# Emptying turned probabilities before rounding weight pieces, with the pooling matmuls in a bank of their own

## The diff under test

On VectorE and ScalarE the helper that emptied a unit and at once rounded the next weight pieces is cut in two: one empties the unit, one rounds. The rounding now comes after the emptying of turned rows 1 and 3, and on VectorE the rounding that followed a pair's last unit comes after the next pair's first row peaks. Normalising row 2 goes ahead of emptying the second unit. The two pooling matmuls no longer take turns in the banks of the units: each goes into `misc_bank`, the first after the scores of row 0 of pair 3, the second after those of row 2, and their emptying by the two engines is moved to match.

```diff
--- before.py
+++ after.py
@@ -65,10 +65,9 @@
 NPAIR = NH // 2
 FILL = [[("fv", 0), ("fv", 1), ("dq", 0), ("dq", 1)], [("dk", 0), ("dk", 1), ("pu", 0), ("pu", 1)],
         [("dv", 0), ("dv", 1), ("cc", 0), ("ch", 0)], [("cb", 0), ("cc", 1), ("ch", 1), ("cb", 1)]]
-POOL_UNITS = [("pool", 0), ("pool", 1)]
-UNITS = UNITS0 + [u for f in FILL[:-1] for u in f] + POOL_UNITS + FILL[-1]
+UNITS = UNITS0 + [u for f in FILL for u in f]
 NX = 2 * NT
-ON_DVE = ("fv", "dv", "ch", "cb", "pool")
+ON_DVE = ("fv", "dv", "ch", "cb")
 
 
 def unit_engine(n):
@@ -88,13 +87,12 @@
 
 
 
-PIECES = [u for u in UNITS if u[0] != "pool"]
+PIECES = UNITS
 NPIECE = 4
 
 
 
-MIX_ORDER = [0, 1, 6, 7, 2, 4, 5, 3]
-LOW_ORDER = [0, 1, 2, 4, 5, 3]
+MIX_ORDER = [0, 1, 6, 2, 7, 4, 5, 3]
 LATE = 2
 
 
@@ -420,7 +418,7 @@
                                                          sem("norm_ready"))
         turn_full, turn_dve, turn_act = sem("turn_full"), sem("turn_dve"), sem("turn_act")
         head_full = sem("head_full")
-        pads_ready, pool_ready = sem("pads_ready"), sem("pool_ready")
+        pads_ready, pool_ready, pool_full = sem("pads_ready"), sem("pool_ready"), sem("pool_full")
 
         wo_full, wo_free = sem("wo_full"), sem("wo_free")
         mean_ready, rsq_ready, x1p_ready = sem("mean_ready"), sem("rsq_ready"), sem("x1p_ready")
@@ -466,10 +464,7 @@
         def mix_made(eng, c):
 
             eng.wait_ge(mix_high, MIX_ORDER.index(c) + 1)
-            if c in LOW_ORDER:
-                eng.wait_ge(mix_low, LOW_ORDER.index(c) + 1)
-            else:
-                unit_emptied(eng, unit_no(POOL_UNITS[c - 6]))
+            eng.wait_ge(mix_low, MIX_ORDER.index(c) + 1)
 
         def experts(eng, body):
 
@@ -790,14 +785,16 @@
                                               start=(j == 0), stop=(j == NT - 1))
                 mm.then_inc(head_full, 1)
 
-            def pool_units():
-
-                pe.wait_ge(poolw_in, 64)
-                for c in range(2):
-                    pe.wait_ge(pool_ready, c + 1)
-                    o = start_unit(unit_no(POOL_UNITS[c]))
-                    nc.tensor.matmul(o[:, :], pool_wd[:, c, :], pool_u[c][:, 16:528], start=True,
-                                     stop=True).then_inc(unit_full, 1)
+            def pool_unit(c):
+
+                if c == 0:
+                    pe.wait_ge(poolw_in, 64)
+                    pe.wait_ge(cum_act, 5)
+                else:
+                    mix_made(pe, 6)
+                pe.wait_ge(pool_ready, c + 1)
+                nc.tensor.matmul(misc_bank[:, :], pool_wd[:, c, :], pool_u[c][:, 16:528], start=True,
+                                 stop=True).then_inc(pool_full, 1)
 
             for p in range(NPAIR):
                 def project_thirds(first, last):
@@ -806,7 +803,7 @@
 
                 scores(p, 0)
                 if p == NPAIR - 1:
-                    pool_units()
+                    pool_unit(0)
                 project_thirds(0, 1)
                 scores(p, 1)
                 project_thirds(1, 2)
@@ -814,6 +811,8 @@
                     weigh_values(p - 1)
                 project_thirds(2, 3)
                 scores(p, 2)
+                if p == NPAIR - 1:
+                    pool_unit(1)
                 project_thirds(3, 4)
                 scores(p, 3)
                 project_thirds(4, 6)
@@ -1229,9 +1228,9 @@
             def split_pool_mix(c):
 
                 dve.wait_ge(mix_high, MIX_ORDER.index(6 + c) + 1)
-                nc.vector.scalar_tensor_tensor(out=mix_L[:, 6 + c, :], in0=unit_bank[unit_no(POOL_UNITS[c]) % 2][:, :],
+                nc.vector.scalar_tensor_tensor(out=mix_L[:, 6 + c, :], in0=misc_bank[:, :],
                                                scalar=pool_s[:, c:c + 1], in1=mix_H[6 + c].bitcast(F32),
-                                               op0=ALU.mult, op1=ALU.subtract).then_inc(unit_dve, 1)
+                                               op0=ALU.mult, op1=ALU.subtract).then_inc(mix_low, 1)
 
             def split_out(half, k):
 
@@ -1264,12 +1263,15 @@
                     nc.vector.tensor_tensor(mixT[:, 4 + c, :], unit_bank[n % 2][:, :], conv_c, ALU.mult)\
                         .then_inc(unit_dve, 1)
 
-            def after_unit(u):
+            def empty_unit(u):
 
                 if u[0] in ("fv", "dv"):
                     empty_values(u)
                 elif u[0] in ("ch", "cb"):
                     convolve(u)
+
+            def split_after(u):
+
                 for k in pieces_after(u):
                     split_low(k)
 
@@ -1277,29 +1279,35 @@
                 row_peaks(p, 0)
                 if p == NPAIR - 1:
                     split_pool_mix(0)
-                    split_pool_mix(1)
+                if p:
+                    split_after(FILL[p - 1][3])
                 row_peaks(p, 1)
                 normalise(p, 0)
                 if p:
                     split_head_mix(p - 1)
-                after_unit(FILL[p][0])
+                empty_unit(FILL[p][0])
                 row_peaks(p, 2)
                 normalise(p, 1)
+                if p == NPAIR - 1:
+                    split_pool_mix(1)
+                split_after(FILL[p][0])
                 row_peaks(p, 3)
-                after_unit(FILL[p][1])
-                if p == NPAIR - 1:
-                    split_conv_mix(4)
                 normalise(p, 2)
+                empty_unit(FILL[p][1])
                 empty_turned(p, 0)
                 normalise(p, 3)
                 empty_turned(p, 1)
+                split_after(FILL[p][1])
+                if p == NPAIR - 1:
+                    split_conv_mix(4)
                 empty_turned(p, 2)
-                after_unit(FILL[p][2])
+                empty_unit(FILL[p][2])
                 empty_turned(p, 3)
+                split_after(FILL[p][2])
                 if p >= NPAIR - 2:
                     split_out(0, 2 * p - 4)
                     split_out(0, 2 * p - 3)
-                after_unit(FILL[p][3])
+                empty_unit(FILL[p][3])
             split_conv_mix(5)
             split_head_mix(3)
 
@@ -1775,10 +1783,9 @@
 
             def round_pool_mix(c):
 
-                n = unit_no(POOL_UNITS[c])
-                act.wait_ge(unit_full, n + 1)
+                act.wait_ge(pool_full, c + 1)
                 act.wait_ge(chan_in, 16 * 8)
-                nc.scalar.mul(mix_H[6 + c], unit_bank[n % 2][:, :], pool_s[:, c:c + 1]).then_inc(mix_high, 1)
+                nc.scalar.mul(mix_H[6 + c], misc_bank[:, :], pool_s[:, c:c + 1]).then_inc(mix_high, 1)
 
             def split_out(half, k):
 
@@ -1786,10 +1793,13 @@
                     ins = nc.scalar.copy(o_H[half][c], o_w[:, c, half * 512:(half + 1) * 512])
                 ins.then_inc(o_high, 1)
 
-            def after_unit(u):
+            def empty_fill(u):
 
                 if unit_engine(unit_no(u)) == "act":
                     empty_unit(u)
+
+            def split_after(u):
+
                 for k in pieces_after(u):
                     split_high(k)
 
@@ -1797,30 +1807,35 @@
                 exponentials(p, 0)
                 if p == NPAIR - 1:
                     round_pool_mix(0)
-                    round_pool_mix(1)
                 exponentials(p, 1)
                 if p:
                     round_head_mix(p - 1)
-                after_unit(FILL[p][0])
+                empty_fill(FILL[p][0])
+                split_after(FILL[p][0])
                 exponentials(p, 2)
+                if p == NPAIR - 1:
+                    round_pool_mix(1)
                 exponentials(p, 3)
-                after_unit(FILL[p][1])
-                if p == NPAIR - 1:
-                    round_conv_mix(4)
+                empty_fill(FILL[p][1])
                 empty_turned(p, 0)
                 if p == 0:
                     empty_sums(3)
                 empty_turned(p, 1)
+                split_after(FILL[p][1])
+                if p == NPAIR - 1:
+                    round_conv_mix(4)
                 empty_turned(p, 2)
                 if p == 0:
                     empty_sums(4)
-                after_unit(FILL[p][2])
+                empty_fill(FILL[p][2])
+                empty_turned(p, 3)
+                split_after(FILL[p][2])
                 if p >= NPAIR - 2:
                     act.wait_ge(wo_in, 16)
                     split_out(0, 2 * p - 4)
                     split_out(0, 2 * p - 3)
-                empty_turned(p, 3)
-                after_unit(FILL[p][3])
+                empty_fill(FILL[p][3])
+                split_after(FILL[p][3])
             round_conv_mix(5)
             round_head_mix(3)
             for k in range(NT):
```

## The program it belongs to

```python
def reference(x, w_in, b_f, conv_w, pool_w, pool_scale, w_o, ...):
    proj = x @ w_in[l]
    fq, fk, fv, dq, dk, dv, cb, cc, ch, pu, fl = jnp.split(proj, offsets, axis=-1)
    log_f = jax.nn.log_sigmoid(fl + b_f[l]).transpose(0, 2, 1)
    ya = forgetting_attention(fq, fk, fv, log_f)      # 4 heads of 64, causal softmax
    yb = dilated_attention(dq, dk, dv)                # 4 heads of 64, three dilated windows
    yc = cb * causal_conv3(cc * ch, conv_w[l])
    yd = grouped((trailing_means(pu) - pu) @ pool_w[l]) * pool_scale[l]
    mix = jnp.concatenate([ya, yb, yc, yd], axis=-1) @ w_o[l]
    x = layer_norm(ALPHA * x + mix, ln1_g[l], ln1_b[l])
    comb = route(x, w_router, router_bias)            # best group of 4, then top 2 in it
    return layer_norm(ALPHA * x + moe_ffn(x, comb, w_gate[l], w_up[l], w_down[l]), ln2_g[l], ln2_b[l])
```

## The kernel as it stood

| | before |
|---|---|
| median of 3 runs | 601.35 us |
| lowest and highest | 596.66 and 601.73 us |
| profiled execution, its own time | 603.07 us |
| its span | 601.0 us |
| TensorE busy | 538.6 us, 90% of the span |
| VectorE busy | 413.0 us, 69% |
| ScalarE busy | 336.9 us, 56% |
| GpSimd busy | 95.2 us, 16% |
| mean granted TensorE clock | 0.954 |

### Profiler output for the unedited kernel

How to read it: one execution, slowest core, us unless ns; L and a number is a source line. 1 busy time by engine, 2 the same in 40 slices (tenths; PEclk the granted TensorE clock), 3 DMA queues, 4 the chain that set the end, 5 groups by cost and what they waited for, 6 DMA issues and landing times.

```text
span 601.0 us, 7383 instructions
## 1 busy us (share of the span) xinstructions
PE 538.6 (90%) x2672; PEld 393.1 (65%) x2672; DVE 413.0 (69%) x630; ACT 336.9 (56%) x499; POOL 95.2 (16%) x59
## 2 busy tenths in 40 slices
PE   5899999898799999948999999999999999998930
PEld 3467776767557778846777777767777767765720
DVE  2433533344636266676598888998888998989687
ACT  3332444233433325466397877787777788776461
POOL 0000000390000000011222012222012222000674
PEclk9999999899899999858999999999999999999975
DMA  8732220290000991529999999999999999981623
GB/s 274 204 70 71 70 71 1 70 339 11 2 0 1 359 405 56 196 90 352 313 372 398 375 371 375 396 402 386 372 387 389 391 406 381 373 321 53 230 77 140
DMA packets 39411, 143.51 MB, mean 239 GB/s; under 512 B 8244, under 2 KB 18612, under 8 KB 35288
## 3 DMA queue, kind: packets, MB, share of 16 engines
q1 hardware_dynamic: 36296, 132.14, 58.7%
q0 software_dynamic: 2944, 10.49, 5.7%
q10 hardware_dynamic: 144, 0.52, 0.2%
HBM read 133.05 MB, written 10.09 MB: 238 GB/s over the span
## 4 chain that ended last, share of the span: by engine, by line
PE 74%; DVE 9%; issue 6%; DMA 5%; ACT 3%; POOL 1%; SPq 0%; DVEq 0%; POOLq 0%; ACTq 0%
PE bank L954 9%; PE bank L702 5%; PE bank L942 5%; PE bank L946 5%; PE bank L943 5%; PE bank L1028 4%; PE bank L697 4%; PE bank L1029 4%; PE bank L981 4%; PE bank L960 4%; PE bank L698 4%; DMA wbuf<-in_w_up_dram 3%; PE bank L754 2%; PE bank L841 2%; PE bank L926 2%
## 5 line engine op out<-in xcount | busy, mean ns | idle before, releaser
L2045 POOL DMA_INDIRECT v_region<-x_rows,small x16 | 47.4, 2960 | 327.0 <-DVE small L1416 326.4
L1354 DVE TENSOR_TENSOR low_w<-wbuf,up_H 128x1024 fp32r<-128x1024 f32 x64 | 74.2, 1215 | 6.4 <-ACT up_H L1834 6.4
L1448 DVE TENSOR_TENSOR low_w<-wbuf,down_H 128x1024 fp32r<-128x1024 f32 x64 | 75.0, 1214 | 2.3 <-ACT down_H L1901 2.3
L1424 DVE TENSOR_TENSOR low_w<-wbuf,gate_H 128x1024 fp32r<-128x1024 f32 x64 | 74.1, 1219 | 0.0
L1834 ACT CAST up_H<-wbuf 128x1024 fp32r<-128x1024 f32 x64 | 62.3, 1049 | 11.4 <-DMA wbuf<-in_w_up_dram 11.4
L1834 ACT CAST gate_H<-wbuf 128x1024 fp32r<-128x1024 f32 x64 | 62.5, 1061 | 0.0
L1901 ACT CAST down_H<-wbuf 128x1024 fp32r<-128x1024 f32 x64 | 62.4, 1058 | 0.0
L697 PE MATMUL bank<-xT_H,in_H 128*128 128x512 f32 x128 | 53.8, 421 | 4.3 <-DVE mix_L L1232 4.3
L698 PE MATMUL bank<-xT_L,in_H 128*128 128x512 f32 x128 | 51.8, 405 | 0.0
L1028 PE MATMUL bank<-up_H,xH 128*96 128x512 f32 x128 | 51.5, 402 | 0.0
L942 PE MATMUL bank<-gate_H,xH 128*96 128x512 f32 x128 | 51.2, 400 | 0.0
(11 more groups left out here) (217 smaller groups left out, 1048.8 us busy)
## 6 DMA issues: line engine op xcount, KB each, us to landing
wbuf<-in_w_gate_dram SPq DMA_DIRECT2D x16, 2048.0 KB, 12.8
wbuf<-in_w_up_dram SPq DMA_DIRECT2D x16, 2048.0 KB, 17.3
wbuf<-in_w_down_dram SPq DMA_DIRECT2D x16, 2048.0 KB, 12.8
wbuf<-in_w_in_dram SPq DMA_DIRECT2D x10, 1024.0 KB, 5.5
y_rows<-mix_region SPq DMA_DIRECT2D x15, 384.0 KB, 11.7
x_sb<-in_x_dram SPq DMA_DIRECT2D x8, 512.0 KB, 6.4
wbuf<-in_w_o_dram SPq DMA_DIRECT2D x1, 4096.0 KB, 16.4
x_rows<-wbuf SPq DMA_DIRECT2D x4, 512.0 KB, 3.2
```

The source lines that it names most:

```text
L1354: nc.vector.tensor_tensor(up_L[b][:, c, :], up_w[b][:, c, :], up_H[:, c, :].bitcast(F32), ALU.subtract).then_inc(up_low, 1)
L1424: nc.vector.tensor_tensor(gate_L[b][:, c, :], gate_w[b][:, c, :], gate_H[:, c, :].bitcast(F32), ALU.subtract).then_inc(gate_low, 1)
L1448: nc.vector.tensor_tensor(down_L[b][:, c, :], down_w[b][:, c, :], down_H[c].bitcast(F32), ALU.subtract).then_inc(down_low, 1)
```

## Timing with the edit

The kernel now needs 2.8% less time.

| | before | after |
|---|---|---|
| median | 601.54 us (4 runs, 596.66 to 603.13) | 584.98 us (4 runs, 583.25 to 585.42) |
| ratio, 95% interval | | 0.972, 0.966 to 0.978 |
| profiled execution, its own time | 603.07 us | 585.09 us |
| its span | 601.0 us | 583.0 us |
| TensorE busy | 538.6 us | 533.0 us |

The change makes the kernel 16.6 us faster by the medians. VectorE and ScalarE do the same work as before, and TensorE is busy 5.6 us less with the same 2,672 matmuls.

What follows compares the result with a forecast made beforehand. TensorE was taken to bound the four pairs of heads. Waits of 7.0 + 4.3 + 0.8 = 12.1 us, less 2 us returning, plus 2.4 us of clock, made 12.5 us: 601.35 - 12.5 = 588.9 us, range 583.5 to 594.5.

Steps and rivals of the forecast that it cites:

- VectorE's early rounding caused 7.0 us of waits for the turned row: Four pairs of heads: TensorE waits four times, 7.0 us together, for VectorE to empty the first turned row; the change removes this.
- the 1.23 us remainder of pair 1: Pair 1: VectorE makes a weight remainder, 1.23 us, ahead of normalising and emptying, though it is wanted only four units later.
- row 0 is emptied before any rounding: In the pairs: row 0 is emptied before any rounding, while TensorE still has a third of a unit to compute.
- the bank of its own takes the 4.3 us wait away: Unit cb 0: with the pooling result in its own bank, the unit starts without the 4.3 us wait for VectorE.
- everything behind the last unit shifts whole: After pair 3: its last matmuls release token and expert weight loads, 16.15 us of the path, so the gain stays whole.
- half of the 1.6 us of waits for row peaks goes: Third wait of TensorE: row peaks before rounding take perhaps half of 1.6 us, counted as 0.8 us.
- about 2 us of waits come back: Allowance taken off the removed waits: an estimated 2 us returns as short waits for ScalarE or VectorE.
- the removed waits are worth just their listed length: TensorE's waits in the pairs: counted at listed lengths, 7.0 + 4.3 + 0.8 = 12.1 us.
- 2.4 us of clock come back: Pairs 1 and 3: up to 5.2 us lost at the lower clock, of which 2.4 us return with the waits gone.
- The way to the other side: Postponed roundings hold VectorE and ScalarE at rows 2 and 3, waits of 3 us or more; about 604 us; slower: 0.03.

## Afterwards

### Why the prediction was right, and where its sizes were off

The forecast was 588.9 us, a gain of 12.5 us, with a range of 583.5 to 594.5 us. The measured time is 584.98 us, a gain of 16.6 us.

The main cause: while TensorE filled its time with projections during the attention of four pairs of heads, it stood idle for 12.98 us, waiting for VectorE, and the change brought that down to 1.35 us. Two things held TensorE up. In all four pairs VectorE worked through its fixed order, in which a remainder of a weight or of a mixer's output, and before that its wait for ScalarE's rounding, stood ahead of the turned row of probabilities waiting in its bank; and in the last pair the pooling result sat in the bank of the next unit. With the order alone changed the kernel took 589.35 us, with the bank alone 595.73 us, with both 584.98 us.

- That VectorE's early rounding caused 7.0 us of waits for the turned row, and that they go: right. With the order alone changed, the first three pairs took 31.23, 30.81 and 30.91 us in place of 32.86, 36.33 and 34.81 us. Two details were not as told. The prediction named the 1.23 us remainder of pair 1 and left out the idle wait for ScalarE ahead of it: between the transposes of row 0 and its emptying VectorE spent 1.76 us idle, 1.15 us on the remainder and 0.86 us on normalising row 2, while in pairs 0 and 2 two remainders, 2.28 us, were the largest part. And it said that row 0 is emptied before any rounding, but the roundings that follow the last unit of the pair before and the first unit of the pair still stand ahead of it; they caused no wait in the first three pairs. The new order also moves the normalising of row 2 ahead, and no run parts that from the moved rounding; by its length, an estimate, it can have given at most 0.86 us in each pair.
- That the bank of its own takes the 4.3 us wait away: right. With the bank alone changed, the last pair fell from 40.17 to 34.86 us.
- That everything behind the last unit shifts whole: right, 405.4 us from there to the end before and 405.0 us after; four more traces, of kernels with parts of the change or with the wait filled, took between 402.6 and 406.5 us there.
- That half of the 1.6 us of waits for row peaks goes, and that about 2 us of waits come back: too much. That left 2.8 us, and 1.35 us were left. All three old waits for row peaks went, and one new wait of 1.35 us came, for the row peaks of the last pair. Against 10.1 us net forecast, idle time fell by 11.6 us.
- That the removed waits are worth just their listed length: too little. In a full stream each matmul's record is 0.40 us long while the next starts 0.23 us later, so the record before a wait covers about 0.17 us of it. And score matmuls behind a wait came in two lots, one for each head, as VectorE emptied the two banks one after the other: the four of row 3 in pair 1 took 1.60 us together, and 1.13 us in the changed kernel, though one record is 0.64 us long in both. The list of waits counts neither. By subtraction this makes some 1.9 us, what is left of the 5.63 us of busy time when the clock's part is taken off.
- That 2.4 us of clock come back: right in kind, too small. TensorE's granted clock had been at half (1.2 of 2.4 GHz) for some microseconds behind the wait in pair 1, and in pair 3 from about the middle of the 4.28 us wait until some 5 us behind it. With the pair 3 wait filled by idle matmuls and no wait removed, that pair was 2.1 us shorter at full clock; and in that same run pair 1 had its 1.96 us wait without any fall of the clock and took 34.70 us in place of 36.33 us, 1.6 us less. That makes 3.7 us of clock in the profiled execution of before, the 1.6 us of pair 1 being there in some executions only.
- The way to the other side, that postponed roundings hold rows 2 and 3 up: it did not happen. In the first three pairs TensorE was busy in the whole of each stretch.

So the terms that were mis-sized are the allowance for returning waits, the price of a wait beyond its length, and the clock; in the traces they make 17.3 us where 12.5 us were forecast. The medians show 16.6 us, as the profiled execution of before was one of the slower ones: its granted clock was 0.954, and over 19 more runs of that kernel the clock went from 0.954 to 0.968 and the time from 604.1 to 598.4 us.

One part of the change gave nothing that can be measured: with ScalarE's order put back and VectorE's and the bank kept, the kernel took 583.47 us (581.42 to 585.31). In that trace TensorE waited for nothing in the pairs. ScalarE there rounds the output weights 2.7 us earlier, counted from the last pair's first scores, and VectorE reaches that pair's row peaks in time.

The Trainium skill names, in "Perfetto Trace Analysis" (Optimization Strategy), a gap that repeats on the engine which should be saturated as something that can mean too few buffers. Both kinds stood side by side here: the pooling wait was one of buffers (3.5 and 0.9 us stayed with the old banks), while the gap that repeated in all four pairs closed with the banks as they were, by order alone.

### What to carry to other kernels

When an engine that bounds a stage waits for a short copy by another, look at what stands in front of that copy in the other engine's order, and whether it is long or itself waiting for a third engine; work that is wanted much later goes behind the copy. A result that must be emptied through two engines in turn should not sit in a bank that the next unit needs. Where such waits pull down TensorE's clock, the gain is larger than the waits listed, but price the low clock by busy time outside the wait, not by the mean clock of the stretch: in the last pair the mean gave 3.2 us, and 2.1 us were measured.

### What the runs showed of the hardware

The same wait does not always cost the same clock. In pair 1 TensorE waited 1.96 us for the turned row in three profiled executions: of the kernel before, of the one with only the pooling's bank changed, and of the one with only the later pooling wait filled. The three do the same up to there; the clock then fell to half in the first two (36.33 us for the pair both times) and stayed in the third:

```profile
84.33:119.03 34.70, 31.78 (x157) 22.62 (x156) 13.85 (x37) 13.14 (x29) 5.15 (x5) 1.00 0.20 61
```

Two-microsecond slices behind that wait, which ended at 107.8 us, in the kernel before:

```profile
108.00:110.00 2.00, 2.00 (x10) 1.64 (x9) 0.96 (x3) 0.37 (x1) 0.00 (x0) 0.72 0.19 64
110.00:112.00 2.00, 2.00 (x9) 1.61 (x8) 0.00 (x1) 0.00 (x0) 0.00 (x0) 0.50 0.00 0
```

and in the kernel before with the later wait of pair 3 filled:

```profile
108.00:110.00 2.00, 2.00 (x12) 1.70 (x11) 0.99 (x3) 0.37 (x1) 0.00 (x0) 1.00 0.19 60
110.00:112.00 2.00, 2.00 (x14) 1.70 (x13) 0.56 (x1) 0.48 (x1) 0.00 (x0) 1.00 0.03 8
```

The wait of 2.7 us in pair 2 left the clock at 1.00 in every trace that has it. The Trainium skill, "TensorE: Matmul & The Clock Gate" (Part 1: The HAM clock gate), says that the low clock is the default and that activity releases it; the filled wait agrees (1.00 over pair 3 where it had been 0.92). In these traces a wait is thus a chance of a fall, and its length alone does not tell whether one follows. That a kernel with fewer waits also varies less is not shown: the changed kernel took 583.25 to 585.42 us over 4 runs, but the one without any wait in the pairs 581.42 to 585.31 us over 4, and the kernel before 598.4 to 604.1 us over 19.
